# One decoder step: input rows load first, eight key buffers, value pages in them, an earlier exponential, mean products between chunks, 128-row state products

### Which function is being tuned?

```
for l in range(2):
    mod = silu(c) @ ada_w[l] + ada_b[l]              # six vectors: sh1 sc1 g1 sh2 sc2 g2
    proj = (_layernorm(x) * (1 + sc1) + sh1) @ w_in[l]
    # group A: differential softmax attention (4 heads); the samples also see 1024 cached
    #          tokens each: 8 pages of 128 keys and values, found through page_table
    # group B: gated delta rule with a short convolution and a state per head (4 heads)
    x = _layernorm(ALPHA * x + g1 * (concat(o_a, o_b) @ w_out[l])) * ln1_g[l] + ln1_b[l]
    h2 = _layernorm(x) * (1 + sc2) + sh2
    f = swiglu(h2) if l == 0 else top-2-of-8 experts(h2)
    x = _layernorm(ALPHA * x + g2 * f) * ln2_g[l] + ln2_b[l]
```

### What was edited?

- Tables: x and lambda load directly behind the constants, the vectors after them; the six modulation weights move from ACT's list to SP's, behind the tables. The late tables move behind the fourth projection weight, and the waits for them to where they are first needed. PE runs 24 fill products before it waits for the tables.
- Key pages have eight buffers: the four of `kring` and four in `hT`, which is free once the value rows of the layer are done (`s_va`).
- Value pages 4 to 7 of the last sequence go into `kring` once its pages there were transposed, two pages to a semaphore (`s_vt`).
- All modulation weights of layer 1 and the output weights of both layers stand behind the value pages on SP.
- On ACT the exponential of pair i+1 follows the copies of its last key page, ahead of the second row copy of pair i; the loop is written out, and the table load before the last exponential is gone.
- Mean products of the norms after the output projections and the dense mixer are done two at a time behind the chunks.
- The state products take all 128 rows of `kdm` and `vn`; the mask is zero in the upper 64.
- Some semaphores are merged (`s_var` into `s_mean`, `s_silc` into `s_vec`, `s_tailT` into `s_kT`, `s_qbz` into `s_ones`), with their counts adapted.

```diff
+        khome = hT[:, :, :].rearrange("p k t -> p (k t)")[:, 0:4 * 512].rearrange("p (a n) -> p a n", a=4)
+        def key_slot(n):
+            return kring[:, n, :] if n < 4 else khome[:, n - 4, :]
...
             ld(C[:], t_c)
+            ld(xrow[:, 0:2, :], x_p[0].rearrange("(a p) n -> p a n", p=P))
+            ld(xrow[0:NS, 2, :], x_s.rearrange("s t n -> (s t) n"))
+            for l in range(DEPTH):
+                ld(lamb[:, l, :], lam_p[l:l + 1].rearrange("o a b -> o (a b)").to_broadcast([P, 256]))
...
-            ld(xrow[:, 0:2, :], x_p[0].rearrange("(a p) n -> p a n", p=P))
-            ld(xrow[0:NS, 2, :], x_s.rearrange("s t n -> (s t) n"))
...
+            for k in range(RING):
+                pos = ada_pos(0, 0, k)
+                sp.dma_start(ring[:, pos % RING, :], ada_src(0, 0, k)).then_inc(full(pos)[0], 16)
             for k in range(RING, KT):
                 load_ada(0, 0, k)
...
                     load(chunk(POS_WIN[l] + c), wsrc(w_in[l], WIN_COLS[c]), POS_WIN[l] + c)
+                    if l == 0 and c == 3:
+                        late_tables(sp)
...
-                if l == 0:
-                    for k in range(RING):
-                        load_ada(1, 0, k)
-                else:
-                    out_weights()
...
-                        if l or not isinstance(s, int):
+                        if last and p >= 4:
+                            sp.wait_ge(s_kt, 64 * l + 53 + p)
+                        elif l or not isinstance(s, int) or s:
                             sp.wait_ge(s_vd, 64 * l + s * NPG + p - 7)
-                        sp.dma_start(vring[:, p, :], cache_v[l, bass.ds(pg, 1)].rearrange("o k h d -> (o k) (h d)")
-                                     ).then_inc(s_vf[p], 16)
+                        home = kring[:, p - 4, :] if last and p >= 4 else vring[:, p, :]
+                        sp.dma_start(home, cache_v[l, bass.ds(pg, 1)].rearrange("o k h d -> (o k) (h d)")
+                                     ).then_inc(s_vt[p // 2 - 2] if last and p >= 4 else s_vf[p], 16)
                 v_pages(0)
-                with sp.Fori(1, NSEQ) as s:
+                with sp.Fori(1, NSEQ - 1) as s:
                     v_pages(s)
+                v_pages(NSEQ - 1, True)
                 if l == 0:
-                    for k in range(RING, KT):
+                    for k in range(KT):
                         load_ada(1, 0, k)
-                    out_weights()
+                out_weights()
...
-                        if p >= 4 or not isinstance(s, int) or s > 0 or l > 0:
-                            pool.wait_ge(s_kt, 64 * l + s * NPG + p - 3)
-                        pool.dma_start(kring[:, p % 4, :], cache_k[l, bass.ds(pg, 1)].rearrange("o k h d -> (o k) (h d)")
-                                       ).then_inc(s_kf[p % 4], 16)
+                        if not isinstance(s, int) or s > 0 or l > 0:
+                            pool.wait_ge(s_kt, 64 * l + s * NPG + p - 7)
+                        if isinstance(s, int) and s == 0 and p == 4:
+                            pool.wait_ge(s_va, 2 * (l + 1))
+                        pool.dma_start(key_slot(p), cache_k[l, bass.ds(pg, 1)].rearrange("o k h d -> (o k) (h d)")
+                                       ).then_inc(s_kf[p], 16)
...
+            def ln_mean(n, ks):
+                for k in ks:
+                    pe.wait_ge(s_lnin, KT * n + k + 1)
+                    m = mm(ps[:, 0, 0:NTOK], mean1[:], xT[:, k, :], start=(k == 0), stop=(k == KT - 1))
+                    if k == KT - 1:
+                        m.then_inc(s_mean, 1)
+            def ln(n, k0=0):
+                ln_mean(n, range(k0, KT))
...
+                    if d:                                   # dense mixer, behind chunk d
+                        ln_mean(3, (2 * d - 2, 2 * d - 1))
...
+            pe.wait_ge(s_ones, 2)
+            fill(24, 7)
             pe.wait_ge(s_tab, N_TABLES)
...
-                                       kdm[h % 2][s // 4][0:nt, (s % 4) * P:(s % 4 + 1) * P],
-                                       c3(vn, P)[0:nt, h, :], start=True, stop=True)
+                                       kdm[h % 2][s // 4][:, (s % 4) * P:(s % 4 + 1) * P],
+                                       c3(vn, P)[:, h, :], start=True, stop=True)
...
                     two_tiles(w, 2 * c, mixT).then_inc(s_chunk, 1)
-                ln(4 * l + 1)
+                    if c:
+                        ln_mean(4 * l + 1, (2 * c - 2, 2 * c - 1))
+                ln(4 * l + 1, 6)
...
-            for k in range(RING):
-                pos = ada_pos(0, 0, k)
-                nc.scalar.dma_start(ring[:, pos % RING, :], ada_src(0, 0, k)).then_inc(full(pos)[0], 16)
...
-                def pair(i):
+                pair_q(0)
+                pair_k(0, range(2 * NPG))
+                for i in range(NPAIR - 1):
                     pair_q(i + 1)
                     pair_k(i + 1, range(0, LEAD - 1))
-                    pair_exp(i)
+                    if i == 0:
+                        pair_exp(0)
                     pair_k(i + 1, range(LEAD - 1, LEAD + 1))
                     probs_out(i)
                     pair_k(i + 1, range(LEAD + 1, LEAD + 2 + NPG))
                     rows_out(i, 0)
                     pair_k(i + 1, range(LEAD + 2 + NPG, 2 * NPG))
+                    pair_exp(i + 1)
                     rows_out(i, 1)
                     turned_out(i)
-                ln_exp_table()
-                pair_exp(NPAIR - 1)
```

More of the change, by code:

```diff
@@ L357, in trunk_kernel @@
         s_pO = sem("p_out")
-        s_qbz = sem("q_blocks_zero")
         s_qb = sem("q_blocks")
-        s_kf = [sem(f"k_page_{i}") for i in range(4)]
+        s_kf = [sem(f"k_page_{i}") for i in range(8)]
         s_vf = [sem(f"v_page_{i}") for i in range(8)]
+        s_vt = [sem(f"last_v_page_{i}") for i in range(2)]
         s_kt = sem("k_page_transposed")
@@ L520, in tables, with late_tables, ld_late @@
             ld(vrow[8:72, 3, :], c_s.rearrange("a (f p) -> (a f) p", p=P))
[L521 to L522 removed]
+        def late_tables(sp):
+            def ld_late(dst, src):
+                N_TAB[1] += 16
+                sp.dma_start(dst, src).then_inc(s_tab2, 16)
             ld_late(dP[:], t_dp.rearrange("p (a n) -> p a n", a=2))
@@ L1010, in _ @@
                 pe.wait_ge(s_pev, N_WIN * (l + 1))
+                if l == 0:
+                    pe.wait_ge(s_tab2, N_LATE)
                 narrow(wba[:, l * KT:, :], 6)
@@ L1146, in value_page @@
                     out = lambda h: ps[32 * h:32 * h + 32, 7 - 2 * a, 0:P]
-                    pe.wait_ge(s_vf[p], 16 * (2 * g + a + 1))
+                    tail = isinstance(i, int) and i == NPAIR - 1 and n >= NPG + 4
+                    if tail:
+                        pe.wait_ge(s_vt[p // 2 - 2], 32 * (l + 1))
+                    else:
+                        pe.wait_ge(s_vf[p], 16 * (2 * g + a + 1 - (l if p >= 4 else 0)))
+                    page = kring[:, p - 4, :] if tail else vring[:, p, :]
                     for h in range(H):
-                        m = mm(out(h), ptb[:, p, 32 * h:32 * h + 32], vring[:, p, h * P:(h + 1) * P], start=(p == 0), stop=False)
+                        m = mm(out(h), ptb[:, p, 32 * h:32 * h + 32], page[:, h * P:(h + 1) * P], start=(p == 0), stop=False)
                     m.then_inc(s_vd, 1)
@@ L1460, in _ @@
             link(A(siluC[:, :, 0:1], cps[:, 0:8].rearrange("p (k o) -> p k o", o=1), ACT.Silu))
-            A(siluC[:, :, 1:9], cps[:, 8:72].rearrange("p (s k) -> p k s", k=8), ACT.Silu).then_inc(s_silc, 1)
+            A(siluC[:, :, 1:9], cps[:, 8:72].rearrange("p (s k) -> p k s", k=8), ACT.Silu).then_inc(s_vec, 1)
             ln_exp_table()
@@ L1606, in pair @@
                     pair_k(i + 1, range(LEAD + 2 + NPG, 2 * NPG))
+                    pair_exp(i + 1)
                     rows_out(i, 1)
                     turned_out(i)
-                pair_q(0)
-                pair_k(0, range(2 * NPG))
-                pair(0)
-                with act.Fori(1, NPAIR - 1) as i:
-                    pair(i)
-                ln_exp_table()
-                pair_exp(NPAIR - 1)
                 probs_out(NPAIR - 1)
```

59 lines of the change are left out of this document (24 added, 35 removed).

### What did one profiled run look like?

The page is one execution under the profiler, slowest core; times in us unless marked ns, Lnnn a source line. Parts: engine busy times, 40 slices in busy tenths (PEclk is TensorE's granted clock), DMA queues, the critical chain, the costliest instruction groups (busy, mean ns, idle before and its releaser), DMA issues.

```text
span 2481.1 us, 35774 instructions
## 1 busy us (share of the span) xinstructions
PE 2211.0 (89%) x14379; PEld 1593.1 (64%) x14380; DVE 474.2 (19%) x1119; ACT 400.1 (16%) x822; POOL 89.0 (4%) x165
## 2 busy tenths in 40 slices
PE   5997778898999989977788959999799989999996
PEld 2773446885776767634487749974699548737743
DVE  2134114432000023231153340000100010000002
ACT  2114432202000021134322030000100000000002
POOL 0000320000000000003100000000000000000000
PEclk9999988979999999999798989999899999998998
DMA  8437874122333233387701026886487859996991
GB/s 274 152 111 283 272 267 153 39 85 67 120 119 111 96 102 119 102 306 252 231 1 39 34 94 233 299 281 233 158 286 261 300 202 340 393 387 227 361 389 64
DMA packets 217550, 486.42 MB, mean 196 GB/s; under 512 B 15072, under 2 KB 94636, under 8 KB 211218
## 3 DMA queue, kind: packets, MB, share of 16 engines
q1 hardware_dynamic: 202706, 430.80, 49.2%
q0 software_dynamic: 13792, 46.74, 5.6%
q10 hardware_dynamic: 864, 6.29, 0.6%
HBM read 474.81 MB, written 8.98 MB: 195 GB/s over the span
## 4 chain that ended last, share of the span: by engine, by line
PE 74%; DMA 8%; DVE 7%; ACT 4%; issue 4%; SPq 1%; POOL 0%; POOLq 0%; DVEq 0%; ACTq 0%
PE ps L735 19%; PE ps L812 16%; PE ps L879 9%; PE ps L778 4%; DMA region<-in_cache_k_dram 4%; PE ps L849 3%; PE ps L923 2%; PE ps L792 2%; PE ps L899 2%; PE ps L1016 2%; DMA ring<-in_moe_w_down_dram 2%; DMA region<-in_cache_v_dram 2%; PE ps L729 1%; PE ps L714 1%; DMA ring<-in_moe_w_up_dram 1%
## 5 line engine op out<-in xcount | busy, mean ns | idle before, releaser
L812 PE MATMUL ps<-region,ring 128*128 128x224 f32 (+1 forms) x2816 | 435.8, 315 | 6.2 <-DMA ring<-in_moe_w_up_dram 6.2
L812 PEld LDWEIGHTS ps<-region,ring 128*128 128x128 f32 x2816 | 423.7, 191 | 26.5 <-issue 24.1
L735 PE MATMUL ps<-hT,ring 128*128 128x320 f32 x1472 | 397.0, 433 | 5.3 <-ACT hT L1434 5.3
L735 PEld LDWEIGHTS ps<-hT,ring 128*128 128x128 f32 x1472 | 279.4, 190 | 121.9 <-ACT hT L1434 5.9
L879 PE MATMUL ps<-ring,big 128*128 128x512 f32 (+1 forms) x528 | 234.7, 600 | 6.1 <-DMA ring<-in_moe_w_down_dram 6.1
L879 PEld LDWEIGHTS ps<-ring,big 128*128 128x128 f32 (+1 forms) x528 | 94.2, 182 | 138.2 <-issue 128.3
L1099 PE MATMUL ps<-C,region 128*128 128x128 f32 x512 | 87.5, 299 | 36.1 <-DMA region<-in_cache_k_dram 35.2
L2200 DVE TENSOR_TENSOR big<-hT,ps 128x896 f32<-128x896 f32 (+3 forms) x24 | 19.8, 827 | 476.4 <-PE ps L812 476.4
L675 POOL DMA_DIRECT2D region<-in_cache_k_dram x128 | 70.4, 550 | 901.3 <-PE ps L1099 865.4
L729 PE MATMUL ps<-mean,onesm 128*128 128x128 f32 x690 | 97.4, 294 | 2.7 <-ACT ctmp L1518 1.7
L1099 PEld LDWEIGHTS ps<-C,region 128*128 128x128 f32 x512 | 57.7, 148 | 63.3 <-DMA region<-in_cache_k_dram 51.1
(11 more groups left out here) (343 smaller groups left out, 2013.4 us busy)
## 6 DMA issues: line engine op xcount, KB each, us to landing
ring<-in_moe_w_up_dram SPq DMA_DIRECT2D x144, 1024.0 KB, 8.0
ring<-in_moe_w_down_dram SPq DMA_DIRECT2D x80, 1024.0 KB, 9.5
ring<-in_ada_w_dram SPq DMA_DIRECT2D x42, 1024.0 KB, 6.6
region<-in_cache_k_dram POOLq DMA_DIRECT2D x128, 256.0 KB, 4.5
region<-in_cache_v_dram SPq DMA_DIRECT2D x128, 256.0 KB, 4.6
ring<-in_w_in_dram SPq DMA_DIRECT2D x28, 1024.0 KB, 5.3
ring<-in_moe_w_up_dram SPq DMA_DIRECT2D x32, 768.0 KB, 5.8
ring<-in_dense_w_up_dram SPq DMA_DIRECT2D x22, 1024.0 KB, 5.1
```

The source lines that it names most:

```text
L735: m = mm(ps[:, b + o, 0:n], w[:, k, o * P:(o + 1) * P], rhs[:, k, 0:n], start=(first and k == 0), stop=(last and k == nk - 1))
L812: m = mm(ps[:, 2 * part + t // 2, 256 * (t % 2):256 * (t % 2) + n], w[:, kk, t * P:(t + 1) * P], XE[:, k, t0:t0 + n], start=(k == 0 and t ...
```

### What were the times without the change?

| | us |
|---|---|
| runs (median of 3) | 2483.13 (2481.43 to 2488.94) |
| profiled execution | 2482.73, span 2481.1 |
| PE busy | 2211.0 (89% of the span) |
| DVE / ACT / POOL busy | 474.2 / 400.1 / 89.0 |
| opening, to the first projection | 60.38 |
| experts of layer 1 | about 1481 to 2448 |

### Did it help?

New time over old: 0.985, so faster.

The changed kernel took 2443.02 us (median of 4 runs, 2438.55 to 2448.5), the kernel before 2482.28 us in the same comparison: ratio 0.985, 95% interval 0.9828 to 0.9872. The forecast was 2430 us, its range 2405 to 2456.

The account below looks back on a forecast made before the run. TensorE (PE) held 74% of the chain of waits, so only stretches where PE waits or runs at half clock were counted. The terms sum to -52.5 us: 2482.7 - 52.5 = 2430 us, range 2405 to 2456.

Parts of the forecast that it names:

- Opening: Start to first projection: tables land sooner, first transpose at 11 us, clock perhaps kept up; -17 us, bounds -12 and -21.
- First pair: First pair of the paged attention: eight key buffers remove PE's waits for key pages; -10.0 and -7.6 us.
- Pair steps: Three pair steps of the attention, both layers: 70% of 18.9 us of key-page waits goes; -13.2 us.
- The exponential: Last pair: the wait for scaled probabilities goes, -8.2 us for two layers; row copies delayed in pair steps, +3 us.
- Last value pages: Last pair: SP's issuing pace, not a buffer, sets the landing; a shared semaphore costs; +1 us, bounds -9 and +2.
- Modulation weights of layer 1: Behind layer 0's attention: these weights, now behind the value pages on SP, land late; +2 us, bounds 0 and +6.
- Mean products: Norms at three places: PE pays in full for products done between chunks; +0.5 us each, +1.5 us, bounds 0 and +3.
- State products: End of the delta rule: products of 128 rows may keep the upper clock level; -4 us, bounds -10 and +0.5.
- Rival 1: Pair steps: DMA binds and every key wait becomes a value wait, so the 13.2 us go; 2443 us, chance 0.22.
- Rival 2: State products: the clock does not follow the rows of the products, so the 4 us go; 2434 us, chance 0.12.
- Rival 3: Last pair: the last value pages do come sooner, -9 in place of +1 us; 2420 us, chance 0.07.
- Rival 4: Attention: eight key loads in flight crowd out value pages, slower than before; 2490 us at 12.5 us landing, chance 0.05.

Follow-up runs that it names:

- two-queue run: The changed kernel with the ten small vector tables issued on ACT's queue instead of SP's; 2441.57 us, ratio 0.9843.
- four-buffer run: The changed kernel with four key buffers as before instead of eight; 2469.90 us, ratio 0.9944.
- wide version: The changed kernel with mean products back, POOL issuing the last four value pages, and 20 opening fill products of 256 columns; 2425.49 us, ratio 0.9769.
- 64-row run: The changed kernel with 64-row state products as before instead of 128-row ones; 2449.91 us, ratio 0.9875.

### Why was the prediction right, point by point?

Where the time went was right, and the range held; 2430 was 13 us low, 8.6 of which the profiled execution shows. That it came so near is in part luck: four rows of the table gave 6 us more than forecast and hid part of the 14 that the others lacked.

- **Opening**, -17 forecast, -13.5 measured. The term was mis-sized in two places. The first transpose came at 13.16, not 11 us: my sum of bytes and issues ended at 11 and left out the weights issued right behind the tables, with which the last of them shares the engines (the reading that fits the two-queue run, which doesn't price it). And the 2 us for a clock kept up failed: the fill ended 3.66 us too soon, and the transposes ran at a clock of 0.52.
- **First pair**, -17.6 forecast, -20.9 measured, each layer over 10 us. The sum named the buffers, and the weights that leave the stretch only in passing; what the four-buffer run leaves for these is about half, 11.1 us.
- **Pair steps**, with the exponential: -18.4 forecast, -19.3 measured. Key waits fell by 16.9 us in the two layers, value waits rose by 6.5 (2.6 of the earlier trace rows and 2.7 in layer 1, against 5.2 and 6.6): 10.4 of 18.9, where I took 70%.
- **The exponential**: the wait went, but 8.2 us was too much. What ends last in the last pair is SP's page pace; PE that starts 4 us sooner waits 1.5 and 1.1 us longer for pages there (5.9 against 4.4, 5.8 against 4.7). The run with the old order prices the edit at 4.6 us.
- **Last value pages**: +1 forecast for the buffers, and they are worth about nothing (-0.2 and -0.9 us without them). The +3.1 of this stretch is mostly what the exponential gave back.
- **Modulation weights of layer 1**: +2 forecast, 3.7 us of waits measured and 1.2 at the lower clock behind them. The mechanism and the queue were right: SP reaches them at 341.0 us, 373.5 on the old scale against 374 forecast, and the sixth is multiplied at 361.1, 393.6 against 392. What the term lacked is the lower clock behind the waits, and the weights ahead of the sixth: they land 2.5 us apart, and PE waits 0.7 us for the fourth, 1.4 for the fifth and 1.4 for the sixth.
- **Mean products**: +1.5 forecast, +2.2 measured. The price is 0.75 us a place: at the output projections by the run that puts them back, at the dense layer by its time to the norm's squares (292.50 us in six of the kernels with the move, 291.75 before and 291.74 in the wide version). The +0.53 of the table there is a sum of chances: 293.92 to the squares, and a norm behind them that the kernel before had at the lower clock (6.27 us for 16 records) and after had not (4.62).
- **State products**: -4 forecast, -5.2 for the stretch measured, 3.9 of it from the first state product on, with DVE's masks as the next wait, as forecast. The rule of the Trainium skill ("TensorE: Matmul & The Clock Gate", "Part 1: The HAM clock gate") that a busy engine gets the full clock is not what these rows show: with 64 rows PE is busy for 7.20 of 7.20 us at a granted clock of 0.50; with 128 rows the second half never was there. The measurement decides here.
- **What no step had**: 3.3 us in the second norm behind the output projection, which ran partly at the lower clock in both layers, in none before.

Rival 1 gave 2443, the very time measured, by luck: its mechanism is refuted, since the pairs did gain. Rival 2 (the clock doesn't follow the rows) is refuted by the 64-row run. Rival 3 needed another queue, not another buffer alone, and gets 5.8 of its 10 us with one. Rival 4 had a true half, value waits that grow, at a sixth of the 39 us that decide (6.5).

### What carries over to other kernels?

A wait that is removed is worth no more than the distance to what ends second: name that second end (here SP's issuing pace) before the gain is counted. A deeper ring pays where each load waits for a buffer to come free (27.6 us here for four more key buffers); a new home for a page paid nothing until another queue issued it sooner. Read the stretch ahead of the one that gains, too: POOL's 9.3 us in the last pairs were 5.8 with the step before. When edits are worth a few us in 2400, cut the traces at the same instructions; totals won't tell them apart.

### What did the runs show of the hardware?

- **The granted clock is partly chance.** In the sample tile of the delta rule the same 64-row steps, with the same waits ahead, ran at the full clock throughout in 4 of 28 layers (0.63 to 0.68 us for eight) and fell to half in the others (1.06 to 1.11), a difference of about 6 us a layer. In the norms behind the output projections, the 1.65 us sit now in one group, now in the next, in a few layers in none. Over the 55 executions of the 13 changed kernels the longer runs of a kernel have the lower mean clock (with the modulation weights ahead 2430.43 us at 0.956, 2448.22 at 0.946; correlation within kernels -0.85), so that such spells are a large part of what runs of one kernel differ by. Why the kernel before had none in these norms, but one behind the dense layer, stays open.
- **Added instructions go with time lost far away.** In 2 of 2 kernels with 40 products in the opening PE stood 20.7 and 20.8 us before the experts, 1400 us later, in which the trace shows no releaser; in the other 12 it was 15.0 to 15.5. The next stand of this kind, 280 us on, is longer in these two as well: 14.6 and 15.8 us, against 11.8 to 13.0. The cause is not shown.
